# Two short weight transfers of each expert item requested by ScalarE instead of SyncE

## The chip, the cores and the metric

The kernel runs on one core of a Trainium2 chip. The metric is device time in microseconds (us) of one execution. Every time below is from the page of one profiled execution, from its trace, or from the list of runs.

## The reference, cut to what matters

Two layers of a bidirectional encoder over 512 tokens (two batches of 256) of width 1,024. Each layer mixes tokens (attention, pooling, convolution, gated), then channels: layer 0 with a dense SwiGLU, layer 1 with a mixture of eight experts, of which each token takes its best two. The part that the change touches is the expert layer:

```
def swiglu(x, w_g, w_u, w_d):
    return (jax.nn.silu(x @ w_g) * (x @ w_u)) @ w_d

def moe_swiglu(x, w_router, b_router, w_g, w_u, w_d):
    logits = (x @ w_router).astype(jnp.float32) + b_router.astype(jnp.float32)
    top_v, top_i = lax.top_k(logits, TOP_K)
    top_w = jax.nn.softmax(top_v, axis=-1)
    ...
    for e in range(N_EXPERTS):
        y = y + combine[..., e:e + 1] * swiglu(x, w_g[e], w_u[e], w_d[e])
    return y
```

`w_g` and `w_u` are 1,024 x 1,408 per expert, `w_d` is 1,408 x 1,024, all float32.

## The kernel before, in words

The first 1,050 us are the two token mixers and the dense channel mixer. The rest is the expert stage, written out by hand, engine by engine. The tokens are gathered by expert into **items** of up to 128 rows, each with one expert's weights; this input makes 11 items. Items 0 to 9 run in a loop on every engine, and the last one, `final`, is written out behind the loop. TensorE, VectorE, ScalarE, SyncE and GpSimd each run their own list and meet at semaphores.

An item's weights come as eight **slabs**: six of gate and up columns (slabs 0 to 5, 2,048 KB each, slab 5 half of that) and two of the down projection's columns (slabs 6 and 7, its halves h = 0 and 1). Slab i lies in slot i % 4 of a ring of four (`eraw` three slots, `erawx` the fourth). A down slab holds 8 of the 11 row blocks of `w_d`. The other 3 come as a **short piece** of 768 KB for each half, called "a" (h = 0) and "b" (h = 1); both use the one buffer `eland`. A row of a slab that one transfer writes is 4,096 bytes, a row of a short piece 1,536.

The weights are worked on in 17 **pieces**: 0 to 9 are halves of slabs 0 to 4, 10 is slab 5, 11 and 12 are slab 6, 13 is "a", 14 and 15 are slab 7, 16 is "b". A piece goes through three engines:

- ScalarE copies it to a rounded high part (`e_split(p)`, the activation at L787: `ewhi`, or `eshi` for a short piece),
- VectorE takes the difference as the low part (`e_low(p)`, L1144: `ewlo`, or `eslo`), which counts up `e_lo`,
- TensorE runs three products (`piece(p)`, L1792 to L1794), which counts up `e_used`.

High and low parts of the long pieces have three buffers each, so the split of piece p + 3 waits until TensorE has used piece p. The short pieces have one. Between pieces the engines work on the hidden features: ScalarE `hidden_tanh` (L823) and `hidden_high(b)` (L829, `hth`), VectorE `hidden_rows` (L1248, L1252) and `hidden_low(b)` (L1258, `htl`), TensorE their transposes (L1776). Piece 13 on TensorE waits for `hidden_low(5)`. ScalarE also requests the next item's rows (`load_rows`, L799), turns them to features (`xg_high`, L811 and L815, after TensorE's transposes at L1747), copies results out (`y_out`, L837) and requests their store (`store_rows`, L802).

SyncE requests all weights, in the order of the list `LOAD`: slabs 3, 4, 5, 6, "a", 7 of the item, then slabs 0, 1, 2 of the next, then "b" of the item. Before each request `slot_free` waits on `e_lo` until VectorE is through with what lay in that buffer: slab 2 of the next item waits for piece 12, "b" for piece 13 (it takes the buffer of "a"), slab 3 of the next item for piece 15.

```
for i in LOAD[AHEAD:]:
    slot_free(i, j)
    expert_load(e, i)
for i in LOAD[:AHEAD]:
    slot_free(i, j + 1)
    expert_load(following, i)
slot_free("b", j)
expert_load(e, "b")
```

In the trace below, item 5's tail lies around 1380 us: piece 13's low part ends at 1382.3, "b" is requested behind it, and piece 16 begins on TensorE at 1396.7.

Of the kernel before, what the change touches and what calls it, by code (L numbers as in the profile page):

```python
# [34 lines left out]
P = 128  # L35
# [4 lines left out]
D = 1024  # L40
KD = D // P
# [7 lines left out]
NE = 8  # L49
FE = 1408  # L50
FET = FE // P
# [24 lines left out]
NPC = len(PIECES)  # L76
# [4 lines left out]
N_BLK = 6  # L81
SLABS = [("gu", b, 4 if b < 5 else 2) for b in range(6)] + [("dn", h, 4) for h in range(2)]
NSL = len(SLABS)
LOAD = [0, 1, 2, 3, 4, 5, 6, "a", 7]
AHEAD = 3


# [65 lines left out]
def build_trunk(nc, x0, x1, dense_w, expert_gu, expert_dn, consts, slots, vecs, mix, lnrow, wr, br, xd, yd, y0, y1):  # L153
    ctx = ExitStack()
    with ctx:
# [314 lines left out]
        @block.sync  # L470
        def _(sp):
            sp.dma_start(cst[:, C_ID:C_ID + P], consts[:, C_ID:C_ID + P]).then_inc(in_cst, 16)
            for b, src in ((0, x0), (1, x1)):
                sp.dma_start(X[:, 2 * b:2 * b + 2, :], src.rearrange("o (t p) d -> p (o t) d", p=P)
                             ).then_inc(in_x[b], 16)
            for g in range(RAW):
                sp.dma_start(raw[:, g, :], dense_w[g]).then_inc(in_ring[g], 16)
                if g == 0:
                    sp.dma_start(cst[:, C_BLK:], consts[:, C_BLK:]).then_inc(in_small, 16)
            sp.dma_start(vec[:, :, :], vecs).then_inc(in_small, 16)  # L480
            sp.dma_start(mixw[:, :, :, :], mix).then_inc(in_small, 16)
            sp.dma_start(wrt[:, :, :], wr.rearrange("o (k p) e -> p (o k) e", p=P)).then_inc(in_small, 16)
            sp.dma_start(brt[:, :], br.broadcast_to([P, NE])).then_inc(in_small, 16)

            def ln_rows(n):

                if n == 2:
                    sp.wait_ge(x_affine_v, TT)
                elif n == 1:
                    sp.wait_ge(x_affine, TT)  # L490
                sp.dma_start(lngb[:, :, :], lnrow[n:n + 1].broadcast_to([P, 2, D])).then_inc(in_ln, 16)

            ln_at = {LAYER_BASE[0] + 40: 0, LAYER_BASE[0] + 100: 1, LAYER_BASE[1] + 40: 2}
            for g in range(RAW, N_DENSE):
                sp.wait_ge(lo_done, g - RAW + 1)
                sp.dma_start(raw[:, g % RAW, :], dense_w[g]).then_inc(in_ring[g % RAW], 16)
                if g in ln_at:
                    ln_rows(ln_at[g])

            sp.wait_ge(mg_lo, 2 * KD)  # L500

            def expert_load(e, i):

                if i in ("a", "b"):
                    h = "ab".index(i)
                    what, b, n, k0, kn = "dn", h, 4, KD, FET - KD
                    dst = by_column(eland, SHORT[h])
                    arrived = in_short
                else:
                    what, b, n = SLABS[i]  # L510
                    k0, kn, dst, arrived = 0, KD, slab(i), in_e[i % ERING]
                if what == "gu":
                    src = expert_gu[bass.ds(e * (2 * FET) + 4 * b, n), :, k0 * P:(k0 + kn) * P]
                else:
                    src = expert_dn[bass.ds(e * KD + 4 * b, n), :, k0 * P:(k0 + kn) * P]
                sp.dma_start(dst, src.rearrange("c p n -> p c n")).then_inc(arrived, 16)

            def slot_free(i, j, before=None):

                before = j - 1 if before is None else before  # L520
                if i == "a":
                    if not isinstance(j, int):
                        sp.wait_ge(e_lo, before * NPC + (SHORT[1] + 1))
                elif i == "b":
                    sp.wait_ge(e_lo, j * NPC + (SHORT[0] + 1))
                elif i >= ERING:
                    sp.wait_ge(e_lo, j * NPC + (SLAB_END[i - ERING] + 1))
                elif isinstance(j, int) and j == 0:
                    if i >= EMAIN:
                        sp.wait_ge(sel_mm, 2)  # L530
                else:
                    sp.wait_ge(e_lo, before * NPC + (SLAB_END[i - ERING] + 1))

            for i in LOAD:
                slot_free(i, 0)
                expert_load(0, i)
                if i == EMAIN - 1:
                    sp.dma_start(slot_no[:, :], slots).then_inc(in_slots, 16)
            sp.wait_ge(rt_tab, 1)
            final = sp.value_load(tab[0:1, 17:18], min_val=NE - 1, max_val=MAX_ITEMS - 1)  # L540
            e = sp.value_load(tab[0:1, 1:2], min_val=0, max_val=NE - 1)
            for i in LOAD[:AHEAD]:
                slot_free(i, 1)
                expert_load(e, i)
            slot_free("b", 0)
            expert_load(0, "b")
            with sp.Fori(1, final) as j:

                e = sp.value_load(tab[0:1, bass.ds(j, 1)], min_val=0, max_val=NE - 1)
                following = sp.value_load(tab[0:1, bass.ds(j + 1, 1)], min_val=0, max_val=NE - 1)  # L550
                for i in LOAD[AHEAD:]:
                    slot_free(i, j)
                    expert_load(e, i)
                for i in LOAD[:AHEAD]:
                    slot_free(i, j + 1)
                    expert_load(following, i)
                slot_free("b", j)
                expert_load(e, "b")
            e = sp.value_load(tab[0:1, bass.ds(final, 1)], min_val=0, max_val=NE - 1)
            before = sp.value_load(tab[0:1, 18:19], min_val=NE - 2, max_val=MAX_ITEMS - 2)  # L560
            for i in LOAD[AHEAD:] + ["b"]:
                slot_free(i, final, before)
                expert_load(e, i)
            for tt in range(TT):
                sp.wait_ge(y_added, 2 * tt + 2)
                sp.dma_start(xd[tt * P:(tt + 1) * P], X[:, tt, :]).then_inc(z_stored, 16)
            for tt in (3, 0, 1, 2):
                if tt == 3:
                    sp.wait_ge(out_pool, 1)
                else:  # L570
                    sp.wait_ge(y_ready, tt + 1)
                dst = (y0, y1)[tt // 2]
                sp.dma_start(dst[0, (tt % 2) * P:(tt % 2 + 1) * P, :], X[:, tt, :]).then_inc(out_done, 16)
            sp.wait_ge(out_done, 16 * TT)
# [3 lines left out]
        def _(act):  # L578
# [191 lines left out]
            for tt in range(TT):  # L770
                act.wait_ge(ln_norm, 2 * TT + tt + 1)
                nc.scalar.activation(xrh[:, tt, :], X[:, tt, :], ACT.Copy).then_inc(xr_hi, 1)

            def e_split(p, j):

                if p in SHORT:
                    act.wait_ge(in_short, j * 32 + 16 * (SHORT.index(p) + 1))
                    if p == SHORT[1]:
                        act.wait_ge(e_used, j * NPC + (SHORT[0] + 1))
                else:  # L780
                    act.wait_ge(in_e[slab_of(p) % ERING], landed(slab_of(p), j))
                    o = RING.index(p)
                    if o >= ESPL:
                        act.wait_ge(e_used, j * NPC + (RING[o - ESPL] + 1))
                    elif not isinstance(j, int):
                        act.wait_ge(e_used, (j - 1) * NPC + (RING[o - ESPL] + 1))
                nc.scalar.activation(parts(p)[0], piece_of_slab(p), ACT.Copy).then_inc(e_hi, 1)  # L787
# [56 lines left out]
            act.wait_ge(rt_tab, 1)  # L844
            final = act.value_load(tab[0:1, 17:18], min_val=NE - 1, max_val=MAX_ITEMS - 1)
            with act.Fori(0, final) as j:
                for p in range(N_GUP):
                    if p % 2 == 1 or p == 10:
                        hidden_tanh(p // 2, j)
                    if p == 6:  # L850
                        act.wait_ge(scattered, 16 * 2 * TT)
                        load_rows(j + 1)
                    if p % 2 == 0 and p >= 2:
                        if p < 10:
                            hidden_high(p // 2 - 1, j)
                    e_split(p + 3, j)
                hidden_high(4, j)
                e_split(14, j)
                hidden_high(5, j)
                e_split(15, j)  # L860
                xg_high(j + 1)
# [5 lines left out]
                y_out(1, j)  # L867
                act.wait_ge(e_y, j * 2 + 4)
                store_rows(j)
            for p in range(N_GUP):  # L870
                if p % 2 == 1 or p == 10:
                    hidden_tanh(p // 2, final)
                if p % 2 == 0 and 2 <= p < 10:
                    hidden_high(p // 2 - 1, final)
                e_split(p + 3, final)
                if p == 2:

                    act.wait_ge(e_out, final * 16 + 16)
# [2 lines left out]
                    nc.scalar.activation(begun[:, :], eps[:, 0:1], ACT.Copy).then_inc(rows_free, 1)  # L881
            hidden_high(4, final)
            e_split(14, final)
            hidden_high(5, final)
            e_split(15, final)
            e_split(16, final)
# [1015 lines left out]
```

## Time and profile before

| What | us |
|---|---|
| median of 3 runs (1697.98, 1699.77, 1704.84) | 1699.77 |
| profiled execution | 1705.03 |
| its span, first to last instruction | 1703.2 |
| TensorE (PE) busy | 1599.3 (94%) |
| VectorE (DVE) busy | 1192.4 (70%) |
| ScalarE (ACT) busy | 835.7 (49%) |
| GpSimd (POOL) busy | 169.5 (10%) |

The profiled execution is 5.3 us longer than the median of the runs shown, and 0.2 us longer than the longest. SyncE's DMA queue moved 290.27 MB, ScalarE's 11.54 MB. The share of busy time is an average over both stages; the expert stage, from about 1,065 us on, has to be read by itself, item by item: which wait ends last in an item, and what the granted TensorE clock does there.

### The profile page before, as it was taken

What the parts mean: (1) busy time and instruction counts of PE and PEld (TensorE: products, weight loads), DVE (VectorE), ACT (ScalarE), POOL (GpSimd) and SP (SyncE); (2) the same over time, 40 slices, a digit from 0 to 9 for tenths busy, and PEclk for the clock granted to TensorE, in tenths of its full rate; (3) what the DMA queues carried; (4) which work ended last, traced back from release to release, by engine and by line L of the source; (5) the groups of instructions that cost most, each with busy time, mean ns of one, the idle gap of its engine ahead of it and who ended that gap; (6) DMA issues with size and microseconds to landing.
All of it is one profiled execution on the core that took longest, in us unless ns stands there. A gap on an engine that the chain in (4) does not pass through costs nothing.

```text
span 1703.2 us, 19901 instructions
## 1 busy us (share of the span) xinstructions
PE 1599.3 (94%) x7381; PEld 1291.4 (76%) x7381; DVE 1192.4 (70%) x1383; ACT 835.7 (49%) x1117; POOL 169.5 (10%) x112
## 2 busy tenths in 40 slices
PE   7999999999999999999999998899999999998982
PEld 6877778888888888877777785677787778777772
DVE  6888647584444323589885756897897778878896
ACT  5344442242222211434444324677776777777763
POOL 0400006060000000014000420100000000000030
PEclk9999999999999999999999998999999999999996
DMA  5222232235453322122222350988988889888973
GB/s 204 75 99 75 75 111 87 87 117 193 164 182 124 124 99 94 68 87 99 75 75 75 112 211 13 407 329 344 362 330 314 314 355 369 316 313 351 356 297 143
DMA packets 92864, 324.51 MB, mean 191 GB/s; under 512 B 6956, under 2 KB 18604, under 8 KB 92288
## 3 DMA queue, kind: packets, MB, share of 16 engines
q1 hardware_dynamic: 83776, 290.27, 45.8%
q0 software_dynamic: 5872, 21.84, 3.3%
q10 hardware_dynamic: 3152, 11.54, 1.9%
q8 instruction: 42, 0.69, 0.2%
q14 instruction: 22, 0.18, 0.0%
HBM read 297.06 MB, written 27.26 MB: 190 GB/s over the span
## 4 chain that ended last, share of the span: by engine, by line
PE 79%; DMA 7%; DVE 7%; issue 3%; ACT 3%; POOL 0%; SPq 0%; ACTq 0%; DVEq 0%; POOLq 0%
PE bank L1512 15%; PE bank L1513 14%; PE bank L1514 14%; PE bank L1792 6%; DMA eland<-expert_dn 6%; PE bank L1793 6%; PE bank L1794 6%; PE bank L1550 4%; PE bank L1552 4%; PE bank L1551 4%; DVE eslo L1144 2%; ACT ewhi L787 1%; DVE ewlo L1144 1%; PE bank L1624 1%; PE bank L1637 1%
## 5 line engine op out<-in xcount | busy, mean ns | idle before, releaser
L921 DVE TENSOR_TENSOR wlo<-raw,whi 128x1024 fp32r<-128x1024 f32 x170 | 239.7, 1413 | 207.2 <-ACT whi L588 206.9
L1512 PE MATMUL bank<-xth,whi 128*128 128x512 f32 (+1 forms) x976 | 381.5, 391 | 2.7 <-DVE wlo L921 2.7
L1513 PE MATMUL bank<-xtl,whi 128*128 128x512 f32 (+1 forms) x976 | 370.8, 380 | 0.0
L1514 PE MATMUL bank<-xth,wlo 128*128 128x512 f32 (+1 forms) x976 | 370.5, 380 | 0.0
L1144 DVE TENSOR_TENSOR ewlo<-eraw,ewhi 128x2048 fp32r<-128x2048 f32 x121 | 275.2, 2289 | 35.8 <-ACT ewhi L787 35.8
L588 ACT ACTIVATE whi<-raw 128x1024 fp32r<-128x1024 f32 x170 | 178.5, 1051 | 137.0 <-PE bank L1552 123.9
L787 ACT ACTIVATE ewhi<-eraw 128x2048 fp32r<-128x2048 f32 x121 | 229.0, 1909 | 32.6 <-PE bank L1794 32.6
L1512 PEld LDWEIGHTS bank<-xth,whi 128*128 128x128 f32 x976 | 184.0, 189 | 51.8 <-issue 8.5
L1513 PEld LDWEIGHTS bank<-xtl,whi 128*128 128x128 f32 x976 | 184.1, 189 | 36.5 <-issue 3.8
L1514 PEld LDWEIGHTS bank<-xth,wlo 128*128 128x128 f32 x976 | 184.0, 188 | 35.4
L1792 PE MATMUL bank<-ewhi,xgh 128*128 128x512 f32 (+1 forms) x528 | 204.6, 388 | 3.9 <-DVE xgl L1229 3.4
L1793 PE MATMUL bank<-ewlo,xgh 128*128 128x512 f32 (+1 forms) x528 | 199.5, 378 | 0.0
L1794 PE MATMUL bank<-ewhi,xgl 128*128 128x512 f32 (+1 forms) x528 | 199.2, 377 | 0.0
L1792 PEld LDWEIGHTS bank<-ewhi,xgh 128*128 128x128 f32 x528 | 102.2, 194 | 22.1 <-issue 3.5
L1794 PEld LDWEIGHTS bank<-ewhi,xgl 128*128 128x128 f32 x528 | 101.3, 192 | 18.9
L1793 PEld LDWEIGHTS bank<-ewlo,xgh 128*128 128x128 f32 x528 | 101.9, 193 | 17.3
L1144 DVE TENSOR_TENSOR ewlo<-erawx,ewhi 128x2048 fp32r<-128x2048 f32 x44 | 100.5, 2285 | 2.4 <-ACT ewhi L787 2.4
L648 ACT ACTIVATE gates<-bank,hvec 128x512 f32<-128x512 f32 x48 | 33.0, 688 | 126.3 <-PE bank L1514 126.3
L1009 DVE SCALAR_TENSOR_TENSOR cv<-hpad,vec,cv 128x512 f32<-128x512 f32 x120 | 89.9, 750 | 3.1
L787 ACT ACTIVATE ewhi<-erawx 128x2048 fp32r<-128x2048 f32 x44 | 84.3, 1916 | 0.0
L1144 DVE TENSOR_TENSOR eslo<-eland,eshi 128x1536 fp32r<-128x1536 f32 x22 | 38.6, 1754 | 50.2 <-ACT eshi L787 50.2
L1792 PE MATMUL bank<-ewhi,hth 128*128 128x512 f32 x176 | 71.7, 408 | 1.6 <-DVE ewlo L1144 1.6
(285 smaller groups left out, 2402.0 us busy)
## 6 DMA issues: line engine op xcount, KB each, us to landing
eraw<-expert_gu SPq DMA_DIRECT2D x44, 2048.0 KB, 10.9
raw<-dense_w SPq DMA_DIRECT2D x170, 512.0 KB, 3.5
erawx<-expert_gu SPq DMA_DIRECT2D x11, 2048.0 KB, 10.8
eraw<-expert_dn SPq DMA_DIRECT2D x11, 2048.0 KB, 7.9
erawx<-expert_dn SPq DMA_DIRECT2D x11, 2048.0 KB, 10.3
eland<-expert_dn SPq DMA_DIRECT2D x22, 768.0 KB, 10.5
eraw<-expert_gu SPq DMA_DIRECT2D x11, 1024.0 KB, 5.6
item_rows<-zero POOLq DMA_DIRECT2D x8, 1024.0 KB, 4.8
```

The costliest lines, as they stand in the source:

```text
L588: nc.scalar.activation(whi[:, g % SPL, :], raw[:, g % RAW, :], ACT.Copy).then_inc(hi_done, 1)
L787: nc.scalar.activation(parts(p)[0], piece_of_slab(p), ACT.Copy).then_inc(e_hi, 1)
L921: V.tensor_tensor(wlo[:, g % SPL, :], raw[:, g % RAW, :], whi[:, g % SPL, :], ALU.subtract).then_inc(lo_done, 1)
L1009: ins = V.scalar_tensor_tensor(acc, src, w, acc, ALU.mult, ALU.add)
L1144: V.tensor_tensor(lo, piece_of_slab(p), hi, ALU.subtract).then_inc(e_lo, 1)
L1512: mm(out, wh, xh, start=first, stop=False)
L1513: mm(out, wh, xl, start=False, stop=False)
L1514: return mm(out, wl, xh, start=False, stop=last)
L1550: mm(out, ah[:, k, t], wh, start=(k == 0), stop=False)
L1792: mm(out, ah[:, k, :], hi[:, :, cols], start=(k == 0), stop=False)
L1793: mm(out, ah[:, k, :], lo[:, :, cols], start=False, stop=False)
L1794: ins = mm(out, al[:, k, :], hi[:, :, cols], start=False, stop=(k == last - 1))
```

## The change

SyncE no longer requests "a" and "b". ScalarE does, with a new function `short_load(h, e)`, on its own DMA queue: "a" behind the split of piece 7, "b" behind the split of piece 14 and a wait for the low part of piece 13. Since ScalarE must know which expert's weights to ask for, it loads the expert's number at the top of each turn of its loop. Sources, destination, sizes and the semaphore that counts the landings stay.

```diff
-LOAD = [0, 1, 2, 3, 4, 5, 6, "a", 7]
...
-                if i == "a":
-                    if not isinstance(j, int):
-                        sp.wait_ge(e_lo, before * NPC + (SHORT[1] + 1))
-                elif i == "b":
-                    sp.wait_ge(e_lo, j * NPC + (SHORT[0] + 1))
-                elif i >= ERING:
+                if i >= ERING:
...
-                for i in LOAD[AHEAD:]:
+                for i in range(AHEAD, NSL):
                     slot_free(i, j)
                     expert_load(e, i)
-                for i in LOAD[:AHEAD]:
+                for i in range(AHEAD):
                     slot_free(i, j + 1)
                     expert_load(following, i)
-                slot_free("b", j)
-                expert_load(e, "b")
...
+            def short_load(h, e):
+
+                src = expert_dn[bass.ds(e * KD + 4 * h, 4), :, D:FE]
+                act.dma_start(by_column(eland, SHORT[h]), src.rearrange("c p n -> p c n")).then_inc(in_short, 16)
...
             with act.Fori(0, final) as j:
+                e = act.value_load(tab[0:1, bass.ds(j, 1)], min_val=0, max_val=NE - 1)
...
                     e_split(p + 3, j)
+                    if p == 4:
+                        short_load(0, e)
                 hidden_high(4, j)
                 e_split(14, j)
+                act.wait_ge(e_lo, j * NPC + (SHORT[0] + 1))
+                short_load(1, e)
                 hidden_high(5, j)
                 e_split(15, j)
```

The same two requests, the wait and one load of the number go into the last item.

On SyncE, in the loop before, behind slab 7's request stand the three gate and up slabs of the next item and then "b" (`eland`):

```order
61 L516 ISA [waits e_lo]
62 L516 DMA erawx<-expert_dn 128x4x1024
63 L532 REGISTER_ALU
64 L516 ISA [waits e_lo]
65 L516 DMA eraw<-expert_gu 128x4x1024
66 L532 REGISTER_ALU
67 L516 ISA [waits e_lo]
68 L516 DMA eraw<-expert_gu 128x4x1024
69 L532 REGISTER_ALU
70 L516 ISA [waits e_lo]
71 L516 DMA eraw<-expert_gu 128x4x1024
72 L525 REGISTER_ALU
73 L516 ISA [waits e_lo]
74 L516 DMA eland<-expert_dn 128x4x384
75 L547 REGISTER_ALU
76 L547 COMPARE_AND_BRANCH
```

In the changed program the loop ends with the third of those slabs, and slab 3 of the next turn follows it.

On ScalarE, the same place of the loop before: the split of piece 14 (`ewhi<-erawx`), `hidden_high(5)` (`hth`), the split of piece 15, and the first rows of `xg_high`:

```order
563 L787 ACTIVATE ewhi<-erawx 128x2048 [waits e_used,in_e3]
564 L827 REGISTER_ALU
565 L829 ACTIVATE hth<-bank 128x128 [waits h_tr]
566 L784 REGISTER_ALU [waits in_e3]
567 L787 ACTIVATE ewhi<-erawx 128x2048 [waits e_used]
568 L807 REGISTER_ALU
569 L809 REGISTER_ALU [waits xg_lo]
570 L811 ACTIVATE xg_105<-bank,vec 128x128 [waits rows_tr]
```

and with the change (its lines are numbered 12 lower there):

```order
569 L775 ACTIVATE ewhi<-erawx 128x2048 [waits e_used,in_e3]
570 L850 REGISTER_ALU
571 L760 ISA [waits e_lo]
572 L760 DMA eland<-expert_dn 128x4x384
573 L815 REGISTER_ALU
574 L817 ACTIVATE hth<-bank 128x128 [waits h_tr]
575 L772 REGISTER_ALU [waits in_e3]
576 L775 ACTIVATE ewhi<-erawx 128x2048 [waits e_used]
```

Between the split of piece 14 and `hidden_high(5)` there are now a wait for VectorE and a DMA request. "a" comes in at the split of piece 7, ahead of ScalarE's request for the next item's rows:

```order
541 L775 ACTIVATE ewhi<-erawx 128x2048 [waits e_used]
542 L760 ISA
543 L760 DMA eland<-expert_dn 128x4x384
544 L808 REGISTER_ALU
545 L811 ACTIVATE eb<-bank 128x256 [waits e_h,e_used]
546 L769 REGISTER_ALU
547 L775 ACTIVATE ewhi<-eraw 128x2048 [waits e_used,in_e0]
548 L787 ISA [waits scattered]
549 L787 DMA rows<-item_rows 128x1024
```

On ScalarE's queue the next item's rows now stand behind "a"; before, they were alone there.

## Rows read from the trace of the kernel before

**Rows 1.** The chain of waits in order of time: start us, us, what.

```profile
1163.33 10.56 DMA eland<-expert_dn
...
1380.57 1.76 DVE eslo L1144
...
1382.49 10.79 DMA eland<-expert_dn
...
1393.38 1.49 ACT eshi L787
...
1599.67 10.72 DMA eland<-expert_dn
...
1659.76 7.47 DMA eland<-expert_dn
```

**Rows 2.** Who waited for whom, 1070 to 1680 us: us in total, times, longest.

```profile
PE bank L1792 <- DVE eslo L1144: 32.5, 9, 3.8
```

**Rows 3.** Windows: us, busy PE, PEld, DVE, ACT, POOL; granted clock, DMA share, GB/s.

```profile
1395.00:1396.00 1.00, 0.00 (x0) 0.00 (x0) 1.00 (x1) 1.00 (x2) 0.00 (x0) 0.56 1.04 426
...
1396.70:1402.00 5.30, 5.29 (x13) 4.16 (x14) 4.82 (x3) 4.65 (x4) 0.00 (x0) 0.50 0.11 43
...
1506.10:1560.70 54.60, 50.72 (x229) 41.03 (x229) 44.42 (x37) 39.45 (x42) 0.00 (x0) 0.95 0.87 335
1560.70:1613.80 53.10, 48.65 (x229) 39.24 (x229) 44.41 (x38) 39.42 (x42) 0.00 (x0) 1.00 0.89 346
...
1371.00:1397.00 26.00, 22.03 (x113) 18.04 (x112) 18.98 (x19) 18.61 (x24) 0.00 (x0) 0.96 1.03 412
...
1114.00:1118.00 4.00, 2.55 (x11) 2.14 (x12) 3.97 (x5) 3.46 (x9) 0.00 (x0) 1.00 0.91 352
```

**Rows 4.** SyncE's timeline, 1375 to 1436 us: its requests, start us, us.

```profile
1380.31 0.37 SPq L516 DMA_DIRECT2D eraw<-expert_gu  x1
...
1414.62 0.37 SPq L516 DMA_DIRECT2D eraw<-expert_dn  x1
1415.24 0.37 SPq L516 DMA_DIRECT2D eland<-expert_dn  x1
```

**Rows 5.** Landing times: L799's ten `rows`; `eland` requested at 1415; `rows` requested at 1418.9.

```profile
DMA to landing us min/median/max: 6.4/6.8/7.1
...
DMA to landing us min/median/max: 10.4/10.4/10.4
...
DMA to landing us min/median/max: 7.0/7.0/7.0
```

**Rows 6.** The page's DMA issues: KB each, median us to landing.

```profile
eraw<-expert_dn SPq DMA_DIRECT2D x11, 2048.0 KB, 7.9
```

**Rows 7.** ScalarE's timeline, 1375 to 1436 us; in brackets the idle time before.

```profile
1382.04 1.93 ACT L787 ACTIVATE ewhi<-erawx 128x2048 fp32r<-128x2048 f32 x1
1384.58 1.51 ACT L811 ACTIVATE xg<-bank,vec 128x128 f32<-128x128 f32 x4 [0.60 <-PE bank L1747]
...
1418.85 0.36 ACTq L799 DMA_DIRECT2D rows<-item_rows  x1
...
1427.71 1.91 ACT L787 ACTIVATE ewhi<-eraw 128x2048 fp32r<-128x2048 f32 x1
...
1433.23 1.48 ACT L787 ACTIVATE eshi<-eland 128x1536 fp32r<-128x1536 f32 x1
```

**Rows 8.** VectorE's timeline, 1375 to 1436 us.

```profile
1384.77 0.28 DVE L1258 TENSOR_TENSOR htl<-bank,hth 128x128 fp32r<-128x128 f32 x1
```

**Rows 9.** TensorE's timeline, 1108 to 1125 us (item 0): idle before in brackets.

```profile
1115.45 0.49 PE L1792 MATMUL bank<-eshi,hth 128*128 128x512 f32 x1 [1.77 <-DVE htl L1258]
```

**Rows 10.** The instructions of L845, ScalarE's load of a number: ns min/median/max.

```profile
L845 ACTq TENSOR_LOAD <-tab x1: 479/479/479, 1066.5 to 1066.5; - x1
```

**Rows 11.** ScalarE's timeline, 1558 to 1575 us: where its loop turns.

```profile
1565.47 0.35 ACTq L802 DMA_DIRECT2D item_results<-yrows  x1
1566.64 1.92 ACT L787 ACTIVATE ewhi<-eraw 128x2048 fp32r<-128x2048 f32 x1 [1.34 <-PE bank L1794]
```

More of the change, by code:

```diff
@@ L502, in expert_load @@
             def expert_load(e, i):
[L504 to L508, printed above, removed]
-                else:
[L510 to L516, printed above, removed]
+                what, b, n = SLABS[i]
+                if what == "gu":
+                    src = expert_gu[bass.ds(e * (2 * FET) + 4 * b, n), :, :]
+                else:
+                    src = expert_dn[bass.ds(e * KD + 4 * b, n), :, 0:D]
+                sp.dma_start(slab(i), src.rearrange("c p n -> p c n")).then_inc(in_e[i % ERING], 16)
             def slot_free(i, j, before=None):
                 before = j - 1 if before is None else before
-                if i == "a":
-                    if not isinstance(j, int):
-                        sp.wait_ge(e_lo, before * NPC + (SHORT[1] + 1))
-                elif i == "b":
-                    sp.wait_ge(e_lo, j * NPC + (SHORT[0] + 1))
-                elif i >= ERING:
+                if i >= ERING:
                     sp.wait_ge(e_lo, j * NPC + (SLAB_END[i - ERING] + 1))
@@ L532, in slot_free @@
                     sp.wait_ge(e_lo, before * NPC + (SLAB_END[i - ERING] + 1))
-            for i in LOAD:
+            for i in range(NSL):
                 slot_free(i, 0)
@@ L541, in _ @@
             e = sp.value_load(tab[0:1, 1:2], min_val=0, max_val=NE - 1)
-            for i in LOAD[:AHEAD]:
+            for i in range(AHEAD):
                 slot_free(i, 1)
                 expert_load(e, i)
-            slot_free("b", 0)
-            expert_load(0, "b")
             with sp.Fori(1, final) as j:
@@ L550, in _ @@
                 following = sp.value_load(tab[0:1, bass.ds(j + 1, 1)], min_val=0, max_val=NE - 1)
-                for i in LOAD[AHEAD:]:
+                for i in range(AHEAD, NSL):
                     slot_free(i, j)
                     expert_load(e, i)
-                for i in LOAD[:AHEAD]:
+                for i in range(AHEAD):
                     slot_free(i, j + 1)
                     expert_load(following, i)
-                slot_free("b", j)
-                expert_load(e, "b")
             e = sp.value_load(tab[0:1, bass.ds(final, 1)], min_val=0, max_val=NE - 1)
             before = sp.value_load(tab[0:1, 18:19], min_val=NE - 2, max_val=MAX_ITEMS - 2)
-            for i in LOAD[AHEAD:] + ["b"]:
+            for i in range(AHEAD, NSL):
                 slot_free(i, final, before)
@@ L869, in _ @@
                 store_rows(j)
+            e = act.value_load(tab[0:1, bass.ds(final, 1)], min_val=0, max_val=NE - 1)
             for p in range(N_GUP):
@@ L875, in _ @@
                 e_split(p + 3, final)
+                if p == 4:
+                    short_load(0, e)
                 if p == 2:
@@ L883, in _ @@
             e_split(14, final)
+            act.wait_ge(e_lo, final * NPC + (SHORT[0] + 1))
+            short_load(1, e)
             hidden_high(5, final)
```

## The prediction

> **What bounds the kernel now.** I read the chain of waits first, in order of time. It is mostly TensorE, but every item's end holds the same sequence of other engines: VectorE ends piece 13's low part (1380.57 + 1.76 = 1382.33), "b" is requested at 1382.49 and takes 10.79, ScalarE splits it for 1.49, VectorE takes the low part, and only then can TensorE begin piece 16 [rows 1]. There are nine such transfers in the chain, of 10.5 to 10.8 us, from 1163 to 1600 us (the first, fifth and last stand in the rows), and a tenth of 7.47 in the last item. The view of waits has the other side: TensorE waited nine times for `eslo`, 32.5 us in all, 3.6 each, at most 3.8 [rows 2]. So the other 7 us of each transfer are covered by pieces 14 and 15, and the last 3.6 are bare.
>
> The windows show a second price. TensorE begins again at 1396.7, so its wait began at about 1393. From 1395 to 1396 the granted clock falls to 0.56, and from 1396.7 to 1402, with TensorE at work again, it is 0.50, which is 1.2 GHz in place of 2.4 [rows 3]. One item kept the clock: the one from 1560.7, granted 1.00 throughout, took 53.1 us where the one before it, with the fall, took 54.6 [rows 3]. The fall therefore costs 1.5 us an item, in eight items of nine.
>
> Why does "b" take 10.7 us? The rate is at its ceiling then: 412 GB/s from 1371 to 1397 [rows 3]. 786 KB at 412 GB/s are 1.9 us; the rest is start-up and waiting. SyncE requested slab 2 of the next item, 2,097 KB or 5.1 us of transfer, 2.2 us ahead of "b" [rows 4], and the transfers had run at that rate since 1371, so more was under way. On one queue "b" comes after all of it. Those slabs are not needed before "b" is.
>
> **The change part by part.**
>
> "b" itself. It is requested at the same moment, since the wait for piece 13 stays; ScalarE has sent off the split of piece 14 by then, the split behind it starting at 1382.04 [rows 7]. What changes is the queue. The trace has no 768 KB transfer on ScalarE's queue, so its time is bounded by rows. Above: 10.7 us, no better than now. Below: 7.5, what the same transfer needed in the last item, where no slab was asked for ahead of it [rows 1]. The nearest row is ScalarE's own request for the next item's rows, 524 KB, requested at 1418.85 [rows 7], 4.2 us behind slab 6 and 3.6 behind "a" on the other queue [rows 4], a like backlog: ten times 6.4 to 7.1, median 6.8 [rows 5]. It did not wait its turn behind that backlog: "a" landed 10.4 after 1415.24, at 1425.6, and the rows 7.0 after 1418.85, at 1425.9 [rows 4, 5, 7], 0.2 behind "a", though 524 KB alone take 1.3 at 412 GB/s. The two came in together. "b" has 262 KB more; at half of 412 GB/s they take 1.3. I take 6.8 + 1.3 = **8.1 us**, my estimate, against 10.6 now: 2.5 us earlier.
>
> TensorE's wait then is 3.6 − 2.5 = 1.1 us. In item 0 TensorE waited 1.77 us before 1115.45 [rows 9] and the clock around it was 1.00 [rows 3], so I take it that the fall goes too.
>
> The sum: nine items by 2.5 us are 22.5; eight falls by 1.5 us are 12. Together **34.5 us**. Item 0 is not in it (its `eland` was no stop in the chain), nor the last item (7.47 is near the floor already). The profiled execution of 1705.03 would become 1670.5. The median of the runs shown is 5.3 lower, 1699.77; less 34.5, that is **1665 us**.
>
> Can the rest of an item follow? TensorE's own work in the item at full clock is 48.65 us [rows 3], the new length 54.6 − 4.0 = 50.6, so TensorE does not bind yet. An item moves 335 GB/s x 54.6 us = 18.3 MB [rows 3]; at 412 GB/s that is 44.4 us, so the transfers fit, at a busy share of some 0.94 against 0.87.
>
> What "b" takes from others. The slabs on SyncE's queue lose at most its 1.9 us. They belong to the next item, and the latest of them, slab 2, is first split five pieces on.
>
> "a". Its request moves to ScalarE, behind piece 7's split and ahead of the request for rows, so at 1418.85 at the latest; 8.1 us later is 1427.0. It is split at 1433.23 [rows 7]: covered by 6.2 us. It takes at most 1.9 us from slab 6, which lands 7.9 after 1414.62 [rows 4, 6], so at 1424.4 instead of 1422.5; its split is at 1427.71 [rows 7]: covered by 3.3. The rows behind "a" on ScalarE's queue lose up to 1.9 too, 1427.6; their transposes come at the item's end (L811 at 1384.58 [rows 7] is the same step one item earlier, so about 1439). All of it costs nothing; without cover each would cost up to 1.9 us an item.
>
> ScalarE's own time. Two requests of some 0.36 us each [rows 7] and a number's load of 0.48 [rows 10] an item. The load stands where the loop turns: in the item at full clock ScalarE had 1.34 us idle there, in which a request of 0.35 lay [rows 11], so about 1.0 for 0.48. The added wait stands behind piece 14's split. Behind it in line are `hidden_high(5)`, piece 15's split and the rows' features. ScalarE waits until 1382.4 and requests until about 1382.8; piece 15's split starts at some 1383.0, not 1382.04. `hidden_low(5)`, which TensorE's piece 13 waits for, stands at 1384.77 on VectorE [rows 8], 1.5 us behind. ScalarE then has free time until "b" lands. Nothing is lost; if the cover were gone, about 1 us an item. SyncE loses two waits and waits for nothing new.
>
> A page of the Trainium skill speaks against this: "DMA: Bandwidth & Descriptors", section "Issuing engines are not separate DMA queues", says that requests from several engines run on the same 16 DMA engines and that this saves only the time of requesting. By it the sum is 0 and the time 1700. The two landings 0.2 us apart are why I take the other value: all of a queue's bytes need not go ahead of a later request on the other queue.
>
> **The rivals.**
>
> No gain. The 16 engines are at 412 GB/s, and "b" lands when it did, because the bytes in front of it are in the engines already, whatever the queue. For it: the full rate. Against it: the rows that came in with "a" [rows 5]. Time: 1700. Chance 0.10.
>
> This rival is also what the skill's rule above would give.
>
> Slower: turns row by row. If each engine took one row from each queue in turn, "b" with rows of 1,536 bytes against the slabs' 4,096 would get 27% of 412, 112 GB/s, and need 7.0 us in place of 3.8. The start-up is what 6.8 us hold beyond 524 KB at half rate, 4.3, or what 7.47 hold beyond 786 KB at the full rate, 5.6: landing 11.3 to 12.6, 0.7 to 2.0 us later than now, nine times: 1706 to 1718, middle 1712. It decides where "b" gets under 786 KB / 6.4 us = 123 GB/s. For it: the row lengths. Against it: nothing that a row shows by queue. Chance 0.06.
>
> The Trainium skill, "DMA: Bandwidth & Descriptors", section "Queues, rings and completion order", says that an engine takes the queues it has work for in turn, a packet each; with a row to a packet that would be this rival, 1712.
>
> More gain. "b" lands at the floor of 7.5, and the wait of TensorE is gone but for 0.5: nine by 3.1 and eight by 1.5 are 40, at most 54 if items fell to TensorE's 48.65. Time 1646 to 1660, say 1655. Chance 0.10.
>
> The change does not reach the place: ScalarE comes to "b" late, because it waits for piece 14's slab, or its added work shows. Margins of 1 to 6 us stand against it. Time 1690 to 1700. Chance 0.04.
>
> **How the numbers follow.** The forecast has the other 0.70; its own range, for landings from 7.5 to 9.3 us and with or without a few falls of the clock, is 1655 to 1682. A measurement of this kernel can tell about 0.5%, 8.5 us, from no change. Faster by more: 0.70 + 0.10 and a little of the last rival, 0.82. Within: no gain, a third of the row turns, half of the last, 0.14. Slower: the other two thirds of the row turns, 0.04. The range leaves out no gain and slower, and reaches down into more gain: 1646 to 1688.
>
> **What would show it.** In the profile after: `eland` on ScalarE's queue, "b" landing in 7.5 to 9 us in items 1 to 9; TensorE's waits for `eslo` down from 32.5 us to about 10; the clock at 1.00 from 1180 to 1610, and items of 50 to 51 us; slab 6's landing up by 1 to 2 us with no wait on it. I am wrong if "b" still takes over 10 us, if the clock still falls behind the wait, or if a wait on `ewhi` or `hth` takes the place of the one on `eslo`.

## The result and the profile after

| | before | after |
|---|---|---|
| median of 17 runs each, us | 1702.18 | 1706.25 |
| ratio of the times, 95% interval | | 1.0027 [1.0017, 1.0038] |
| profiled execution, us | 1705.03 | 1708.08 |
| its span, us | 1703.2 | 1706.3 |

The forecast was 1665. The time is within 0.5% of the kernel before, and on the slower side of it: the interval leaves 1 out. The page of the kernel after, its busy line and, of its DMA issues (KB each, median us to landing), the weights' and, in the fence behind it, those of `rows` from the view of DMA in the expert stage:

```profile
PE 1597.5 (94%) x7381; PEld 1290.3 (76%) x7381; DVE 1193.2 (70%) x1383; ACT 835.1 (49%) x1118; POOL 169.3 (10%) x112
...
eraw<-expert_dn SPq DMA_DIRECT2D x11, 2048.0 KB, 8.8
...
eland<-expert_dn ACTq DMA_DIRECT2D x22, 768.0 KB, 10.0
```

```profile
rows<-item_rows ACTq DMA_DIRECT2D x10, 512.0 KB, 8.0
```

The chain of waits of the kernel after, in order of time (start us, us, what), at the places of [rows 1]:

```profile
1163.13 11.43 DMA eland<-expert_dn
...
1380.70 1.76 DVE eslo L1142
...
1382.62 11.17 DMA eland<-expert_dn
...
1393.81 1.49 ACT eshi L775
...
1395.33 1.77 DVE eslo L1142
...
1600.56 11.12 DMA eland<-expert_dn
1661.95 8.42 DMA eland<-expert_dn
```

"b" is requested 0.16 us behind the end of piece 13's low part (1380.70 + 1.76 = 1382.46), as before. It goes by another queue, and it lands later: 11.1 to 11.4 us in nine items, where it took 10.5 to 10.8. The last item's "b" takes 8.42 in place of 7.47. The same in TensorE's waits, 1070 to 1680 us (us in total, times, longest), to be held against [rows 2]:

```profile
PE bank L1790 <- DVE eslo L1142: 37.1, 9, 4.3
...
PE bank L1790 <- DVE htl L1256: 6.4, 11, 2.6
PE bank L1790 <- DVE ewlo L1142: 1.6, 1, 1.6
```

The waits for `eslo` grew from 32.5 to 37.1, 0.5 an item, and no wait on `ewhi` or `hth` came in their place. Windows of the kernel after (us; busy PE, PEld, DVE, ACT, POOL; granted clock, DMA share, GB/s), the first over the stretch of [rows 3], the next two behind piece 16's begin on TensorE at 1397.14:

```profile
1371.00:1397.00 26.00, 21.86 (x112) 17.83 (x111) 19.11 (x19) 18.28 (x24) 0.00 (x0) 1.00 1.03 412
...
1398.00:1399.00 1.00, 1.00 (x5) 0.77 (x4) 1.00 (x1) 1.00 (x1) 0.00 (x0) 0.61 0.01 4
...
1399.00:1400.00 1.00, 1.00 (x4) 0.68 (x3) 1.00 (x2) 1.00 (x2) 0.00 (x0) 0.50 0.00 0
```

The rate is the same 412 GB/s, and the clock still falls to 0.50.

Where the 3.1 us between the spans lie can be read off the chain. From the first of these nine requests to the ninth it is 437.4 us now and was 436.3, 1.1 more; from the ninth to the last item's 61.4 and 60.1, 1.3 more; from there to the end 44.4 and 43.4, 0.9 more; the first request comes 0.2 sooner.

### The profile page after: what moved, and what is told of

Read it like the earlier page. It is cut to its first block, busy times and chain, and to the rows that moved or that the text cites. A ratio compares the mean times of both kernels' runs of the same rounds, so it can differ in the third digit from the quotient of the medians.

```text
span 1706.3 us, 19941 instructions
## 1 busy us (share of the span) xinstructions
PE 1597.5 (94%) x7381; PEld 1290.3 (76%) x7381; DVE 1193.2 (70%) x1383; ACT 835.1 (49%) x1118; POOL 169.3 (10%) x112
## 4 chain that ended last, share of the span: by engine, by line
PE 79%; DMA 7%; DVE 7%; ACT 3%; issue 3%; POOL 0%; ACTq 0%; DVEq 0%; SPq 0%; POOLq 0%
PE bank L1510 15%; PE bank L1511 14%; PE bank L1512 14%; DMA eland<-expert_dn 6%; PE bank L1790 6%; PE bank L1791 6%; PE bank L1792 6%; PE bank L1548 4%; PE bank L1550 4%; PE bank L1549 4%; DVE eslo L1142 2%; ACT ewhi L775 1%; DVE ewlo L1142 1%; PE bank L1622 1%; ACT eshi L775 1%
## 5 line engine op out<-in xcount | busy, mean ns | idle before, releaser
L1790 PE MATMUL bank<-eshi,hth 128*128 128x512 f32 x66 | 33.1, 502 | 43.6 <-DVE eslo L1142 37.1
## 6 DMA issues: line engine op xcount, KB each, us to landing
eraw<-expert_gu SPq DMA_DIRECT2D x44, 2048.0 KB, 11.4
erawx<-expert_gu SPq DMA_DIRECT2D x11, 2048.0 KB, 10.7
erawx<-expert_dn SPq DMA_DIRECT2D x11, 2048.0 KB, 10.4
```

Source lines behind the costliest of these rows:

```text
L1790: mm(out, ah[:, k, :], hi[:, :, cols], start=(k == 0), stop=False)
```

## The experiments

The theory formed on this result is the prediction's rival of turns: while both queues have work, each DMA engine takes a row of the one and a row of the other, so that a transfer's share goes by the length of its rows against those beside it. The rivals to it: the queue makes no difference and "b" is late because of the bytes ahead of it, or because of its own short rows; "a", moved too, does the harm; the added work on ScalarE does it.

### "b" alone on ScalarE

The kernel after, with "a" requested by SyncE again, ahead of slab 7 as before:

```diff
                 for i in range(AHEAD, NSL):
+                    if i == 7:
+                        a_load(e, j - 1)
                     slot_free(i, j)
...
                     e_split(p + 3, j)
-                    if p == 4:
-                        short_load(0, e)
```

> Only "b" is requested by ScalarE; "a" goes back to SyncE between slabs 6 and 7. If "b" alone makes the change slower: landing of "b" 11.2 and about 1706, as the changed kernel. If "a" on ScalarE's queue does it (slab 6 or the rows late): about 1702, as before.

Measured: 1706.82 us, ratio 1.0023 [1.0012, 1.0034] to the kernel before. A "b" of its chain, and TensorE's wait:

```profile
1382.88 11.11 DMA eland<-expert_dn
```

```profile
PE bank L1799 <- DVE eslo L1151: 37.7, 9, 4.3
```

The whole of the change's effect is there without "a". What moved the time is "b" alone, and "a" costs nothing that can be told.

### "b" in long rows, on ScalarE

"b" comes from an added input that holds the same numbers as 128 rows of 6,144 bytes in place of 512 of 1,536. Everything else is the kernel after, the waits and ScalarE's work with it.

```diff
+                if h == 1:
+                    src = expert_sh[bass.ds(e * 2 + 1, 1), :, :]
+                    dst = eland[:, :].rearrange("p (c n) -> p c n", c=1)
```

> The changed kernel, but "b" comes from a copy of the same weights laid out with 6,144 bytes contiguous per partition (128 rows) instead of 512 rows of 1,536. Turns theory (each DMA engine takes one row from each queue in turn, so "b" gets r/(r+4096) of 412 GB/s, r its row length): 60%, 247 GB/s, 3.2 us in place of 7.0, landing about 7.4 us behind the request in place of 11.2, TensorE's wait for eslo from 4.1 to about 0.5, no fall of the clock: 9 x 3.7 + 8 x 1.5 = 45 us less than the changed kernel, about 1661. Full-rate theory (the bytes in front are in the engines, the queue and the rows don't matter): landing 11.2, about 1706. Rate theory of ScalarE's queue (72 rows a us whatever else runs): 128 rows in 1.8 us, landing about 6.

Measured: 1666.07 us, ratio 0.979 [0.9772, 0.9807]. First and last "b" of nine in the chain, TensorE's waits, and the window of most of the items:

```profile
1160.76 7.38 DMA eland<-expert_sh
...
1562.40 7.32 DMA eland<-expert_sh
```

```profile
PE bank L1793 <- DVE ewlo L1145: 5.9, 10, 1.6
...
PE bank L1793 <- DVE eslo L1145: 2.4, 9, 0.3
```

```profile
1180.00:1600.00 420.00, 409.54 (x1917) 327.92 (x1915) 374.36 (x313) 329.19 (x343) 8.56 (x4) 1.00 0.94 365
```

The same 786 KB at the same moment on the same queue land 3.8 us earlier. ScalarE's added work is all still there, so it isn't what costs. Over the stretch the clock is 1.00. The time is 5 us above what was expected: TensorE's waits for `ewlo` and `eh` rose from 1.6 and 7.7 us after to 5.9 and 10.7 here; why was not tried.

### "b" in rows half as long, on ScalarE

The same with 1,024 rows of 768 bytes.

```diff
+                if h == 1:
+                    src = expert_sh[bass.ds(e * 16 + 8, 8), :, :]
+                    dst = eland[:, :].rearrange("p (c n) -> p c n", c=8)
```

> The changed kernel, but "b" comes in 1,024 rows of 768 bytes. Turns theory: 16% of 412 GB/s, 65 GB/s, 12 us of transfer, landing about 16 us, 4.8 later than in the changed kernel, nine items: about 1749. Full-rate theory: 11.2, about 1706. Rate theory of ScalarE's queue: 1,024 rows in 14 us, landing about 18.

Measured: 1749.7 us, ratio 1.0274 [1.0255, 1.0294]. Two of the nine in the chain, and the wait:

```profile
1161.41 15.96 DMA eland<-expert_sh
...
1398.65 15.85 DMA eland<-expert_sh
```

```profile
PE bank L1793 <- DVE eslo L1145: 79.3, 9, 9.1
```

### "b" in long rows, on SyncE

The kernel before with those rows of 6,144 bytes. It asks whether long rows are quicker by themselves.

```diff
+                if i == "b":
+                    src = expert_sh[bass.ds(e * 2 + 1, 1), :, :]
+                    dst = eland[:, :].rearrange("p (c n) -> p c n", c=1)
                 sp.dma_start(dst, src.rearrange("c p n -> p c n")).then_inc(arrived, 16)
```

> The kernel before, "b" on SyncE's queue as there, but from the copy with 6,144-byte rows. Turns theory: on one queue rows do not compete, 786 KB at 412 GB/s are 1.9 us with either row length, and the slabs in front decide: landing 10.6, about 1702, no change. If it was the layout by itself that helped in e1 (fewer rows to request or to read): landing 7 to 8, about 1666.

Measured: 1703.87 us, ratio 1.0008 [0.9997, 1.0019].

```profile
1382.41 10.52 DMA eland<-expert_sh
```

```profile
PE bank L1795 <- DVE eslo L1147: 32.5, 9, 3.9
```

On one queue the length of "b"'s rows changes nothing: 10.5 to 10.9 us in the nine items, as in [rows 1]. It matters where two queues share the engines.

### The slabs beside it in rows half as long

The kernel after, with the gate and up slabs stored and requested in rows of 2,048 bytes in place of 4,096. "b" itself is untouched.

```diff
-                    src = expert_gu[bass.ds(e * (2 * FET) + 4 * b, n), :, :]
+                    src = expert_gu[bass.ds(e * (4 * FET) + 8 * b, 2 * n), :, :]
+                    t = eraw[:, i % ERING] if i % ERING < EMAIN else erawx[:, i % ERING - EMAIN]
+                    dst = t[:, 0:n * D].rearrange("p (c n) -> p c n", c=2 * n)
```

> The changed kernel, "b" untouched (512 rows of 1,536 on ScalarE's queue), but the gate and up slabs on SyncE's queue come in rows of 2,048 bytes instead of 4,096. Turns theory: the share of "b" goes from 27% to 43%, 177 GB/s, 4.4 us in place of 7.0; landing about 8.5, 2.2 us earlier than before, clock kept: 1702 - 9 x 2.2 - 12 = about 1670, if the shorter rows do not slow the slabs themselves. If only the row length or size of "b" itself counts: landing 11.2, about 1706.

Measured: 1681.8 us, ratio 0.9877 [0.9856, 0.9899]. Of the chain, two of its "b"; the wait; a window inside the second of them; and the slabs' landing in the view of DMA:

```profile
1214.54 9.01 DMA eland<-expert_dn
...
1422.40 9.01 DMA eland<-expert_dn
```

```profile
PE bank L1793 <- DVE eslo L1145: 17.6, 9, 2.1
```

```profile
1423.00:1431.00 8.00, 7.79 (x39) 6.34 (x38) 5.55 (x5) 6.03 (x12) 0.00 (x0) 1.00 1.05 397
```

```profile
eraw<-expert_gu SPq DMA_DIRECT2D x41, 2048.0 KB, 12.3
```

"b" is quicker by 2.2 us because what lies beside it was cut, and nothing in "b". The time fell 12 us less than expected. Part of it is the landing, 9.0 and not 8.5, with the transfers at 397 GB/s there, not 412. The rest was not split up: the clock, whose falls were to go, still fell to 0.72 behind some of the waits that were left, and the waits for `eh` and `ewlo` rose to 10.4 and 4.5 us from 7.7 and 1.6 after.

### The slab in the way held back

The kernel after, but SyncE asks for slab 2 of the next item only when the low part of piece 15 is done, so behind "b".

```diff
-                    sp.wait_ge(e_lo, before * NPC + (SLAB_END[i - ERING] + 1))
+                    last = SLAB_END[7] if i == 2 else SLAB_END[i - ERING]
+                    sp.wait_ge(e_lo, before * NPC + (last + 1))
```

> The changed kernel, with SyncE holding slab 2 of the next item back until piece 15's low part is done (instead of piece 12's), so that "b" has no slab beside it once slab 1 has landed. Turns theory: first row 3.6 us behind the request, then alone, 1.9 us: landing about 6, no wait for eslo, about 1652 as e4. If ScalarE's queue takes 7 us for 512 rows of 1,536 by itself: landing still 11, about 1706. If slab 2 or 3 then comes late for its split: a wait on ewhi, over 1660.

Measured: 1659.13 us, ratio 0.9734 [0.9712, 0.9756].

```profile
PE bank L1775 <- DVE eh L1251: 11.9, 13, 3.0
...
PE bank L1791 <- DVE ewlo L1143: 3.9, 10, 1.6
PE bank L1791 <- DVE eslo L1143: 0.4, 1, 0.4
```

The wait for "b" is gone in all items but one; with nothing behind slab 1 on the other queue "b" lands 5.4 to 5.7 us after its request in the eight items from 1211 to 1558 us. 7 us fewer came off than expected: TensorE waits 11.9 us for `eh` and 3.9 for `ewlo`, against 7.7 and 1.6 after. Whether the later slab 2 feeds these was not tried.

### "b" ahead of the slab, on SyncE

The kernel before, nothing on ScalarE; in SyncE's list "b" is asked for ahead of slab 2 of the next item.

```diff
                 for i in LOAD[:AHEAD]:
+                    if i == AHEAD - 1:
+                        slot_free("b", j)
+                        expert_load(e, "b")
                     slot_free(i, j + 1)
                     expert_load(following, i)
-                slot_free("b", j)
-                expert_load(e, "b")
```

> The kernel before, with "b" requested by SyncE ahead of slab 2 of the next item instead of behind it. If the place in the queue sets its landing: slab 1 in front ends at about 1385.3 where the request is at 1382.5, then 1.9 us: landing 5 to 6 us in place of 10.7, TensorE's wait for eslo gone, clock at 1.00; 9 x 3.6 + 8 x 1.5 = 44 us less than before, about 1658. If something else holds "b" back (start-up of 7.5 us, as in the last item): landing 7.5, wait 0.5, about 1662. If slab 2 or 3, 2 us later, is then missed: a wait on ewhi in their place.

Measured: **1650.37 us, ratio 0.9698 [0.9681, 0.9716]**, the best of all, ahead of both kernels. SyncE's timeline in one item, how long that "b" took to land, all that is left of TensorE's waits from 1070 to 1690 us, and two windows:

```profile
1356.84 0.37 SPq L516 DMA_DIRECT2D eland<-expert_dn  x1
1357.47 0.37 SPq L516 DMA_DIRECT2D eraw<-expert_gu  x1
```

```profile
DMA to landing us min/median/max: 5.5/5.5/5.5
```

```profile
PE bank L1778 <- DVE eh L1254: 8.5, 5, 2.9
PE bank L1794 <- DVE htl L1260: 5.7, 11, 1.9
PE bank L1794 <- DVE ewlo L1146: 1.6, 1, 1.6
```

```profile
1180.00:1600.00 420.00, 413.34 (x1969) 337.05 (x1967) 385.67 (x324) 336.17 (x350) 15.99 (x7) 1.00 0.98 376
...
1350.00:1450.00 100.00, 99.54 (x484) 81.66 (x483) 91.84 (x78) 80.98 (x86) 0.00 (x0) 1.00 0.99 380
```

TensorE waits no longer for `eslo` and is busy 99.54 us of 100. One item takes 48.5 us, from the request of its "b" at 1356.84 to the next at 1405.30: the items have reached the limit that the prediction saw at TensorE's own 48.65. Slab 2, asked for 0.6 us behind "b" here, brings no wait that was not there before.

## Why the prediction was wrong

**The bound held.** The nine waits, the 3.6 us laid bare in each and the falls of the clock are what the kernel before loses. The last run takes both away and wins 51.8 us against the 1702.13 of the kernel before beside it; the prediction's own limit was 54. Nine waits and eight falls at the prediction's price are only 44. The price of a fall was too low: TensorE's busy time in the two items compared is 50.72 and 48.65 us [rows 3], so a fall costs about 2.1 and not 1.5; in the item that kept the clock TensorE waited 0.5 us for `ewlo` besides. With 2.1 the sum is 49.

**The request held.** "b" at 1382.62, ScalarE sending it behind its wait.

**The step that failed is the share of "b"**: "at half of 412 GB/s they take 1.3", on which 6.8 + 1.3 = 8.1 us rests. "b" got far less than half. By turns of a row its share is 1,536 of 1,536 + 4,096 bytes, 27%. Take the time that "b" needs at the share of each run off its landing:

| run | bytes a row: "b", slabs | share, of GB/s | transfer, us | landing, us | rest, us | rows of "b" seen, us | packets, ScalarE's and SyncE's |
|---|---|---|---|---|---|---|---|
| long rows | 6,144, 4,096 | 60% of 412 | 3.2 | 7.4 | 4.2 | 3.2 | 81, 84 |
| slabs halved | 1,536, 2,048 | 43% of 397 | 4.6 | 9.0 | 4.4 | 4.7 | 340, 339 |
| after | 1,536, 4,096 | 27% of 412 | 7.0 | 11.2 | 4.2 | 7.0 | 236, 237 |
| half rows | 768, 4,096 | 16% of 412 | 12.1 | 15.9 | 3.8 | 11.7 | 625, 603 |

The rest is 3.8 to 4.4 throughout, about the 4.3 that the prediction took for start-up from `rows`. By equal halves the transfer would be 3.8 us in the first, third and fourth run, and they would land together; they lie 8.5 us apart. So the start-up was sized rightly and the transfer was not: 7.0 where the prediction's halves give 3.8. The rival "turns row by row", given 0.06, stood at 11.3 to 12.6 and 1706 to 1718; its low end is what came.

The last two columns are no sums: they are read from the traces, which list the packets of the DMA engines; here a packet is one row. The first row of "b" starts 3.5 to 3.8 us after the request, and "b" lands 0.6 after its last. Between the two, SyncE's queue (q1) and ScalarE's (q10) send nearly equal numbers of rows. The kernel after, from 1387.8 to 1391 us (packets, MB, share of the 16 engines):

```profile
q1 hardware_dynamic: 237, 0.97, 74.0%
q10 hardware_dynamic: 236, 0.36, 30.0%
```

The other counts are from 1365.5 to 1367.5 (long rows), 1427 to 1430 (slabs halved) and 1404 to 1411 (half rows, where 16 of SyncE's are signals of four bytes). A turn is one row: in the list of packets the starts of "b"'s rows recur every 389, 145, 217 and 189 ns in the four runs, in the table's order, and one row of "b" and one beside it take 234 + 159, 65 + 84, 65 + 159 and 36 + 159 ns.

The Trainium skill, "DMA: Bandwidth & Descriptors", section "Queues, rings and completion order", has a DMA engine take its queues in turn, a packet each. The four runs agree, with one row for the packet; the page has a packet typically hold 9 to 17 descriptors, and there the runs decide, in which a turn is one row. The section of the Trainium skill's same page that the prediction cited first, "Issuing engines are not separate DMA queues", would by the prediction's reading have left all four at about 1700; "b" in long rows, at 1666 on ScalarE and 1704 on SyncE, speaks against reading it so.

**The clue was misread.** The row taken as nearest, `rows` at 6.8 us [rows 5], has 128 rows of 4,096 bytes, the slabs' own length (128 x 1,024 elements of four bytes). Beside a slab, turns of a row and halves of the bytes are the same thing for it, so it could not tell the two apart. Nor was it beside a slab alone. The kernel before, from 1422.3 to 1425.3, while `rows` was under way:

```profile
DMA packets 535, 1.26 MB, mean 419 GB/s; under 512 B 31, under 2 KB 347, under 8 KB 535
...
q1 hardware_dynamic: 392, 0.73, 63.0%
q10 hardware_dynamic: 143, 0.52, 42.7%
```

Over 300 of SyncE's packets there are under 2 KB: they are rows of "a". So `rows` and "a" ran side by side to their ends, 0.2 apart, and `rows` had the longer row of the two, where "b" has the shorter one beside a slab. The number to carry over was its count of 128 rows: "b" with 128 rows lands at 7.4, "b" with 512 at 11.2.

**The sum.** Nine landings some 0.5 us later instead of 2.5 earlier are 4.5 us lost, and TensorE's waits show 4.6. The medians differ by 4.1. The gain on the clock did not come, since the wait did not shrink; from 1180 to 1600 us TensorE was busy 389.66 us for 1,779 matmuls, where it was 392.68 for 1,782, so the items in that stretch lost less than their waits did.

**The covers held.** ScalarE's timeline after, at the tail of the same item:

```profile
1382.62 0.38 ACTq L760 DMA_DIRECT2D eland<-expert_dn  x1
1383.12 0.28 ACT L817 ACTIVATE hth<-bank 128x128 fp32r<-128x128 f32 x1 [1.01 <-DVE eslo L1142]
1383.29 1.91 ACT L775 ACTIVATE ewhi<-erawx 128x2048 fp32r<-128x2048 f32 x1
...
1393.81 1.48 ACT L775 ACTIVATE eshi<-eland 128x1536 fp32r<-128x1536 f32 x1 [4.51 <-DMA eland<-expert_dn]
```

The added wait costs ScalarE 1.01 us and piece 15's split starts at 1383.29 (1383.0 was said), but then ScalarE stands idle 4.51 us for "b" all the same. The waits for `htl` grew by 0.7 us in all, those for `ewlo` fell by 0.5. Slab 2, beside "b", took 13.1 us from 1380.43 where it took 11.1, about the 1.9 later that the prediction allowed it. Slab 6 lands after 8.8 where it took 7.9, within the 1.9 allowed, and no wait follows. `rows`, now behind "a", lands after 8.0 where it took 6.8, within the 1.9 too. "a", requested at 1415.58, took 8.8 us and so landed at 1424.4; its split came at 1432.81. It is quicker than "b" with the same rows, for slab 6 ran out beside it: from 1422.6 to 1423.3 ScalarE's queue sends 179 packets and SyncE's one.

The 7.5 us that the rival "more gain" took for a floor is none: "b" landed after 5.5 where SyncE asked for it ahead of slab 2.

## What to carry to other kernels

A second DMA queue does not put a late transfer ahead of what is under way on the first; it gives it a share. While both have work, each engine here took one row of each in turn, so the share is the transfer's row over the sum of the two rows. Work out the landing from it and compare it with waiting in line: at 27% "b" lost 0.5 us by moving, at 43% it won 1.7 and at 60% it won 3.3. If one queue holds everything, order the requests by when each transfer is needed; asking for the needed one ahead of one with slack was worth 3% here, and no queue was added. When a row of the profile is to stand for a transfer that the profile does not have, match its count and length of rows, and those of what ran beside it, not its bytes alone.

## What the runs showed of the hardware that was not expected

Cutting the slabs into rows of 2,048 bytes lowered the rate, 397 GB/s against 412, and the slabs' landing went from 11.4 to 12.3 us.

The clock falls later after the longer wait. Before, it was 0.56 while TensorE still waited [rows 3]; after, TensorE had begun again at 1397.14, and the clock was 0.61 from 1398 and 0.50 from 1399. Over the 6 us behind piece 16's begin it was 0.57 to 0.72 in all nine items after, and 0.50 to 0.58 in seven of nine before (the other two 0.73 and 1.00). With waits of 2.1 us at most (the slabs halved) it was 1.00 in some items and 0.72 in others. What parts these was not tried.
